# A new order of the mixer phase in a two-layer hybrid backbone, and one ScalarE table set for logarithm and exponential

**Profiler page.** How to read it: one execution, slowest core, us unless ns; L and a number is a source line. 1 busy time by engine, 2 the same in 40 slices (tenths; PEclk the granted TensorE clock), 3 DMA queues, 4 the chain that set the end, 5 groups by cost and what they waited for, 6 DMA issues and landing times.

```text
span 1631.8 us, 25771 instructions
## 1 busy us (share of the span) xinstructions
PE 1480.4 (91%) x10585; PEld 1051.8 (64%) x10585; DVE 417.1 (26%) x785; ACT 309.4 (19%) x551; POOL 43.0 (3%) x79
## 2 busy tenths in 40 slices
PE   3899878899999979999977969899999988999995
PEld 2686556676666646666656858676666656666663
DVE  1114301522222212222231161342222221222223
ACT  1133310211111101111112252211111110111111
POOL 3000000300000000000000000000000000000000
PEclk8899879999999999999999986999999999999997
DMA  9747899379999969999992400229999996999990
GB/s 315 243 148 235 268 329 334 109 308 412 422 422 421 409 254 389 420 421 421 421 320 86 147 32 4 103 95 389 418 422 422 420 406 243 410 423 421 417 403 26
DMA packets 146934, 502.03 MB, mean 308 GB/s; under 512 B 8764, under 2 KB 95040, under 8 KB 97600
## 3 DMA queue, kind: packets, MB, share of 16 engines
q1 hardware_dynamic: 144352, 496.38, 77.9%
q0 software_dynamic: 2528, 4.88, 1.0%
HBM read 499.49 MB, written 1.74 MB: 307 GB/s over the span
## 4 chain that ended last, share of the span: by engine, by line
PE 86%; SPq 4%; DVE 3%; DMA 3%; ACT 2%; issue 1%; POOL 0%; DVEq 0%; ACTq 0%
PE ps L1080 27%; PE ps L1107 14%; PE ps L1003 9%; PE ps L1010 8%; PE ps L658 4%; SPq L432 4%; PE ps L908 3%; PE ps L563 3%; DMA ring<-in_w_ada 3%; PE ps L665 3%; PE ps L608 2%; PE ps L842 2%; PE ps L978 2%; PE ps L1044 1%; PE ps L1061 1%
## 5 line engine op out<-in xcount | busy, mean ns | idle before, releaser
L1080 PE MATMUL ps<-ring,hslots 128*64 128x256 f32 x4096 | 453.1, 379 | 7.8 <-issue 5.9
L1080 PEld LDWEIGHTS ps<-ring,hslots 128*64 128x64 f32 x4096 | 297.4, 137 | 178.2 <-issue 43.1
L1107 PE MATMUL ps<-ring,hidT 128*64 128x512 f32 x1024 | 233.8, 598 | 0.0
L1003 PE MATMUL ps<-sel,h_hi 128*128 128x256 f32 x544 | 149.0, 307 | 3.8 <-DVE hslots L1683 3.8
L1107 PEld LDWEIGHTS ps<-ring,hidT 128*64 128x64 f32 x1024 | 67.8, 136 | 118.2 <-issue 109.6
L1003 PE MATMUL ps<-sel,h_lo 128*128 128x256 f32 x544 | 135.5, 282 | 0.0
L1010 PE MATMUL ps<-slotT,y_hi 128*128 128x256 f32 x528 | 130.0, 284 | 5.3 <-DVE y_lo L1722 5.3
L1010 PE MATMUL ps<-slotT,y_lo 128*128 128x256 f32 x528 | 130.0, 284 | 0.0
L1722 DVE SCALAR_TENSOR_TENSOR y_lo<-ps,gslot,y_hi 128x1024 fp32r<-128x1024 f32 x64 | 82.2, 1284 | 177.4 <-ACT y_hi L1359 177.4
L1003 PEld LDWEIGHTS ps<-sel,h_hi 128*128 128x128 f32 x544 | 103.1, 189 | 29.4 <-issue 24.6
L1706 DVE TENSOR_TENSOR hid<-ps,silu_g 128x256 f32<-128x256 f32 x64 | 27.2, 425 | 342.2 <-ACT silu_g L1348 342.2
(11 more groups left out here) (324 smaller groups left out, 1351.2 us busy)
## 6 DMA issues: line engine op xcount, KB each, us to landing
ring<-in_moe_w_gate SPq DMA_DIRECT2D x128, 1024.0 KB, 8.2
ring<-in_moe_w_up SPq DMA_DIRECT2D x128, 1024.0 KB, 9.9
ring<-in_moe_w_down SPq DMA_DIRECT2D x128, 1024.0 KB, 11.5
ring<-in_w_ada SPq DMA_DIRECT2D x48, 1024.0 KB, 11.9
ring<-in_w_in SPq DMA_DIRECT2D x18, 1024.0 KB, 10.3
ring<-in_w_out SPq DMA_DIRECT2D x8, 1024.0 KB, 7.7
ring<-in_sh_w_gate SPq DMA_DIRECT2D x2, 1024.0 KB, 7.3
ring<-in_sh_w_up SPq DMA_DIRECT2D x2, 1024.0 KB, 8.6
```

Source lines behind the costliest of these rows:

```text
L1003: m = mm(o, part[:, g, b * P:(b + 1) * P], sel01[:, buf, g, :], start=(n == 0), stop=(n == 3))
L1080: m = mm(ps[64 * e:64 * e + 64, 5, h * DE:(h + 1) * DE], hslots[:, buf, b, at:at + SLOTS], w[:, b, :], start=(b == 0), stop=(b == KB - 1))
L1107: m = mm(ps[64 * e:64 * e + 64, 6 + c, :], hidT[:, f, 64 * e:64 * e + 64], w[:, f, c * 512:(c + 1) * 512], start=(f == 0), stop=(f == 1))
```

**Timings so far.**

| | us |
|---|---|
| median of 3 runs | 1634.75 (1629.21 to 1634.9) |
| the profiled execution | 1633.62 |
| its span, first to last instruction | 1631.8 |
| PE busy | 1480.4 (91%) |
| DVE, ACT busy | 417.1, 309.4 |
| DMA, mean over the span | 308 GB/s |

**Computes.**

```
m  = silu(cond) @ w_ada + b_ada            # six vectors of 1024: shift, scale, gate, twice
h  = rmsnorm(x) * (1 + sc1) + sh1
u  = h @ w_in                              # 2,464 columns for four mixers:
     A  latent attention (q 256, kv 128, rotary key 32), 4 heads
     B  bidirectional gated recurrence HGRN2 (q, zf, zb, i, g; 256 each), chunks of 32
     C  grouped 2-D Fourier mixing and a 256 x 256 map
     D  grouped-query attention with sinks (q 256, k 128, v 128)
x  = x + g1 * (concat(A, B, C, D) @ w_out)
h  = rmsnorm(x) * (1 + sc2) + sh2
x  = x + g2 * (routed(h, top 6 of 64 experts, SwiGLU 256) + shared(h))
```

**Change tried.** It rewrites the order of everything outside the expert loop:

- The in-projection units come in the order ZF, ZB, HQ, G, I, Q, KV, SK, SQ, FN, into banks 2, 3 and 4 in turn. The first is run k-block by k-block, as the blocks of h come.
- A w_ada unit is now one k-block of 2048 columns (8 KB a partition), used alone by four matmuls of 512 columns. Section 0 runs ahead of layer 0's in-projection as before; sections 1, 2 and 3 run between layer 0's in-projection units and 4 and 5 between layer 1's (`ada_after`).
- Within each in-projection unit, between its two halves, PE does one piece of what used to follow (`middle`): cache transposes, flip, K's transposes (D's key is no longer made feature-major), latent means, KD's transposes, the state product, the rotation.
- ACT and DVE make the gate chain of mixer B during the in-projection, so that its products are ready ahead of the mixer phase. K for the four chunks now has buffers of its own (K0, K1, and xn for the other two).
- The mixer phase: query up-projection, Fourier 1, values, keys, Fourier 2, scores of D, Fourier 3, all within-chunk products, probabilities of D, scores of A, values of D, recurrence output, probabilities of A, head norm, the first projection products, values of A, the rest.
- ACT loads the set natural_log_exp_and_others at the start and after each layer's experts.
- Squares are made on ACT, block by block. The residuals after the out projection and after the experts, xn and h are made block by block, with a semaphore step for each. The next layer's vectors and first gain are made before the last scatter.
- The top-k of both groups is done in joint instructions. The shared down product runs ahead of the first gathers, which have three banks.
- x and the constants are waited for apart; GpSimd's layer loads wait for the first w_ada section; the scratch size of dynamic DMA is 8192.

The core of the diff:

```diff
-IN_UNITS = [(C_Q, 256), (C_KV, KVL + ROPE), (C_HQ, 256), (C_ZF, 256), (C_ZB, 256), (C_I, 256),
-            (C_G, 256), (C_FN, 256), (C_SQ, 256), (C_SK, 256)]
+IN_UNITS = [(C_ZF, 256), (C_ZB, 256), (C_HQ, 256), (C_G, 256), (C_I, 256), (C_Q, 256), (C_KV, KVL + ROPE),
+            (C_SK, 256), (C_SQ, 256), (C_FN, 256)]
...
+ADA_IN = ((1, 2, 3), (4, 5))
+ADA_STEP = ((0, 3, 6, 8), (0, 2, 4, 6, 8))
...
+def ada_after(l, j):
+
+    turns = len(ADA_STEP[l]) - 1
+    if not 0 <= j < turns * len(ADA_IN[l]):
+        return []
+    k, s = ADA_IN[l][j // turns], j % turns
+    return [(k, b) for b in range(ADA_STEP[l][s], ADA_STEP[l][s + 1])]
...
+            def ada(k, b):
+                c0 = (k % 3) * UNIT
+                load(UNIT_AT["ada", k, b], w_ada_v[k // 3, :, b:b + 1, c0:c0 + UNIT])
...
+            def ada_unit(k, b):
+
+                n = UNIT_AT["ada", k, b]
+                unit_full(pe, n)
+                for c in range(4):
+                    m = mm(ps[32 * c:32 * c + 32, ADA_BANK, :], scond[:, b, :], slot(n)[:, c * 512:(c + 1) * 512],
+                           start=(b == 0), stop=(b == ADA - 1))
+                used(m)
...
+                    if j == 0:
+
+                        bank = into(0)
+                        for b in range(KB):
+                            wait(pe, "h_ready", l, b + 1)
+                            wait(pe, "h_ready_lat", l, b + 1)
+                            for h in range(2):
+                                m = mm(ps[:, bank, h * TT:(h + 1) * TT], w[:, b, h * P:(h + 1) * P], hT[:, b, :],
+                                       start=(b == 0 and h == 0), stop=(b == KB - 1), skip_group_check=True)
...
                     used(m)
+                    for k, b in ada_after(l, j):
+                        if b == 0:
+                            pe.wait_ge(mod_taken, k)
+                        ada_unit(k, b)
...
+                wait(pe, "keys_zeroed", l, 1)
+                wait(pe, "qrot_used", l, 1)
+                wait(pe, "fn3_copied", l, 1)
+                for j in range(NCK):
+
+                    w = (j + 1) * CK if j < 2 else P
+                    for n in range(8):
+                        for r in range(2):
+                            m = mm(ps[0:w, AT_BANK[r][n // 4], (n % 4) * T + j * CK:(n % 4) * T + (j + 1) * CK],
+                                   Kt[j][64 * r:64 * r + 64, n, 0:w], Qt[64 * r:64 * r + 64, n, j * CK:(j + 1) * CK],
+                                   start=True, stop=True)
+                m.then_inc(S["at_done"][0], 1)
...
+            act.preload_act_table_set("natural_log_exp_and_others")
...
-                    sig(v.tensor_tensor(xn, xT[:], rstd[:].unsqueeze(1).broadcast_to([P, KB, TT]), ALU.mult), "xn_ready")
-                    wait(dve, "xn_ready", l, k + 1)
-
-                    for b in range(KB):
+
+                    def scaled(b):
+                        sig(v.tensor_tensor(xn[:, b], xT[:, b], rstd[:], ALU.mult), "xn_ready")
+
+                    def modulated(b):
+                        wait(dve, "xn_ready", l, k * KB + b + 1)
                         sig(v.tensor_scalar(hT[:, b, 0:T], xn[:, b, 0:T], gain[:, k, b, 0:1], mod[:, 3 * k, b, 0:1],
                                             ALU.mult, ALU.add), "h_ready")
+
+                    wait(dve, "rstd_done", l, k + 1)
+                    scaled(0)
+                    for b in range(1, KB):
+                        scaled(b)
+                        modulated(b - 1)
+                    modulated(KB - 1)
```

More of the change, by code:

```diff
@@ L71, with unit_plan, put @@
 N_IN = len(IN_UNITS)
-PAIR = 2 * SECT
+ADA = KB
 NSP = 3 * DEPTH
-U_ADA1 = 0
-U_IN = U_ADA1 + PAIR
-U_ADA2 = U_IN + N_IN
 N_OUT = D // 256
[L80 to L92, removed]
+OUT_BANK = (2, 3, 4, 1, 6, 0, 2, 3)
+OF_BANK = (2, 3, 4, 1)
+AT_BANK = ((6, 7), (0, 1))
+ADA_BANK = 7
+ADA_IN = ((1, 2, 3), (4, 5))
[6 more added lines that the diff above has]
+    return [(k, b) for b in range(ADA_STEP[l][s], ADA_STEP[l][s + 1])]
+def unit_plan():
+    at, n = {}, 0
+    def put(*key):
+        nonlocal n
+        at[key] = n
+        n += 1
+    for l in range(DEPTH):
+        if l == 0:
+            for b in range(ADA):
+                put("ada", 0, b)
+        for j in range(N_IN):
+            put("in", l, j)
+            for k, b in ada_after(l, j):
+                put("ada", k, b)
+        for j in range(N_OUT):
+            put("out", l, j)
+        for j in range(3):
+            put("shared", l, j)
+        at["experts", l] = n
+        n += 6 * NPAIR
+    return at
+UNIT_AT = unit_plan()
 R_N1, R_N2, R_QN, R_KVN, R_HGN = 0, 8, 16, 18, 19
@@ L104 @@
 STORES = 8
-ACT_LINKS = 6
-DVE_LINKS = 55
 CONSTS = {}
@@ L661, in token_major, with in_unit @@
-                def token_major(i, w):
-                    bank = into(i)
+                for b in range(KB):
+                    wait(pe, "squares", l, b + 1)
+                    sum_squares(5, b)
+                if l == 0:
+                    for b in range(ADA - 2, ADA):
+                        ada_unit(0, b)
+                    ada_turn(0)
+                def in_unit(j):
+                    unit_full(pe, UNIT_AT["in", l, j])
+                    w_ = IN_UNITS[j][1]
+                    return slot(UNIT_AT["in", l, j])[:, 0:KB * w_].rearrange("p (b n) -> p b n", b=KB)
@@ L1158, in _ @@
             for l in range(DEPTH):
-                chain.layer(l)
                 def copy(dst, src, name=None):
@@ new lines, in _ @@
+                for j in range(N_IN):
+                    bank = 2 + j % 3
+                    for k, b in ada_after(l, j - 1):
+                        if b == ADA - 1:
+                            ada_take(k)
+                    if j == J_SQ:
+                        wait(act, "k_turned", l, 1)
+                        copy(U[:, U_SK, 0:TT], ps[:, 5, 0:TT], "k_copied")
+                        wait(act, "lat_mean", l, 1)
+                        rsqrt(rsq[:], flat(prP[:]), B(6), "lat_rstd", l)
+                        wait(act, "kd_turned", l, 1)
+                        copy(flat(KDt[:]), B(0), "kd_copied")
+                    if j == J_FN:
+                        wait(act, "st_done", l, 1)
+                        copy(o_st[:], ps[:, 1, 0:256], "st_copied")
+                    unit_done(act, UNIT_AT["in", l, j])
+                    if j == 0 and l > 0:
+                        act.wait_ge(out_sem, l * 16 * STORES)
+                    if j == J_KV:
+                        copy(U[:, U_KV, 0:TT], ps[:, bank, 0:TT])
```

976 lines of the change are left out of this document (457 added, 519 removed).

**After the run.** Change in run time: -7.4%.

The changed kernel takes 1512.44 us (median of four, 1511.97 to 1514.39) beside 1632.98 for the kernel before on the same chip. The ratio is 0.9263, with a 95% interval of 0.9249 to 0.9277: some 120 us less. Forecast were 1534 us, 99.6 less. Direction, mechanism and range held; the time was 21.6 us too high. The profiled execution is the slowest of the four, 1514.39 us, 2 above the median, so a difference between two profiles and one between two medians can disagree by that much.

The account below looks back on a forecast made before the run. Outside the untouched, TensorE-busy experts, it saw w_ada load waits in layer 0 and serial latency in layer 1. Layer 0 -69.2, layer 1 -24.4 and tail -6.0 took 1633.6 to 1534 us; range 1505 to 1570.

Parts of the forecast that it names:

- the in-projection behind it: Layer 0's in-projection after its first unit: nine units plus adaLN, turns, moved mixer work and bubbles, 92.7 us.
- transition: Layer 0's last scatter to layer 1's first in-projection unit: block-wise adds, squares and sums end it at 859.1, -15.0 us.
- second norm and router, a layer: After the out projection: norm 3.3 us instead of 8.3, router waiting 5.5 for blocks instead of 4.03; -3.5 us a layer.
- gathers and shared products, a layer: Before the experts: the shared down product no longer waits between gathers for one bank, -1.1 us a layer.
- tail: After the last scatter: the same pipelining as between the layers, with no new product behind it, -6.0 us.
- Start: Up to layer 0's first in-projection unit: eight w_ada units land at 31.2 us, the unit ends at 44.0, -20.6 us.
- Cover by DMA: Layer 0's in-projection: the last w_in unit lands at 124.4 us, TensorE wants it at 129.7, 5 us of cover.
- Gate chain: Beside the in-projection: exponentials, logarithms, scan, differences and products, about 25 us, covered more than twice.
- Mixers and out projection: In each layer: 83 us of TensorE plus about 4 of stalls, 87 us; layer 1 took 110.0 before.
- rival (b): Mixer phase stays bound by serial latency, TensorE at half clock: 105 us a layer instead of 87, 1570 total; chance 0.17.
- rival (d): Short products between in-projection units hold TensorE at 1.2 GHz, doubling both in-projections: 1711 us; chance 0.04.
- Rival (c): ScalarE still switches tables at each Ln and Exp, eight or so loads on the path at 1.28 us: 1544; chance 0.07.

Follow-up runs that it names:

- Experiments 3, 4 and 5: The changed kernel with w_ada in 1 KB rows (1480.99 us, other numbers); all remaining w_ada in layer 0 (1525.14); constants later, without or with fewer early w_ada units (1512.53, 1513.83).
- experiment 2: The changed kernel with the transposes of D's softmax probabilities ahead of the within-chunk products, so TensorE waits for the softmax: 1536.93 us, ratio 0.9409.
- e4_no_preload: The changed kernel without the two lines that load the combined table set: 1523.4 us, ratio 0.9332.
- e9_late_ada: The changed kernel with most constants loaded behind the second w_in unit and fewer w_ada units in layer 0's first turns: 1513.83 us, ratio 0.9264.

**Why the prediction was right, and where a size was off.**

| step | forecast | measured |
|---|---|---|
| first in-projection unit of layer 0 ends | 44.0 | 45.9 |
| the in-projection behind it | 92.7 | 95.6 |
| layer 0's mixers and out projection | 87 | 73.2 |
| transition | -15.0 | -14.8 |
| layer 1's in-projection behind its first unit | 84.5 | 84.5 |
| layer 1's mixers and out projection | 87 | 76.6 |
| second norm and router, a layer | -3.5 | -3.9 and -3.7 |
| gathers and shared products, a layer | -1.1 | -1.3 and -0.8 |
| tail | -6.0 | -8.9 |

**Start.** Long rows did what I said (423 GB/s), and they came before I had them: I let the eight units begin only when x and the constants were in, and they are carried beside each other. But that is not what TensorE then waited for (start, length, instructions, on TensorE in after):

```profile
28.06 3.72 PE L638 MATMUL ps<-HX,cst 128*128 128x256 f32 x16
31.71 1.92 PE L604 MATMUL ps<-ring,scond 128*32 128x512 f32 x16
```

The sums of squares, which I had laid beside the loads, stand ahead of the section's last 16 products. These end at 33.6, where I wrote 32.1. From there to the first unit are 3.4 us (forecast 3), and the unit takes 8.8. I had also said that no wait for w_ada is over 3 us; one here is 3.9.

**Cover by DMA.** I counted 5 us of room for the last w_in unit. It was used up once, for 1.9 us at 50.5, just behind the first unit and not at the end; from there TensorE did not stop. Experiments 3, 4 and 5 show this stretch to be at the limit: whatever adds bytes or shortens rows in it appears as a wait.

**Gate chain.** No wait for it in either in-projection, as forecast: DVE and ACT have 22 to 24 us of work in 91 and 84.

**Mixers and out projection: the term that was mis-sized.** 87 us a layer were forecast, and 73.2 and 76.6 measured. I wrote 83 us of TensorE and 4 of idle time. Idle were 4.9 and 4.6; TensorE was busy 68.3 and 72.0. So rival (b), that the chain of latencies stays, is refuted, and the error is all in the busy time. Of the 83, 14 were the within-chunk products, for which I chose the s0 product's 0.12 us a record between bounds of 7 and 20. They took 5.6 and 8.1, at and even below my lower bound: 8.4 and 5.9 us. That row was 16 records at half clock. Where the products did run at half clock the row was near (the last 64 records in layer 1 took 6.43 us, 0.10 each), but half of the records belong to the products with fewer rows of output (32 and 64, not 128), which took 1.75 us, and layer 0 ran them all at full clock. The other 69 came out at 62.7 and 63.9, 6.3 and 5.1 less. I had taken them over from layer 1's old rows, at a mean clock of 0.81, and had only moved pieces out. The old stretch ran at half clock for 40 us (967.5 to 981, 988 to 1001.5, 1004.5 to 1018), the new one for 13 in layer 1 and 7 in layer 0, at mean clocks of 0.91 and 0.95. I priced rival (d), that the change might lower the clock, and never that it might raise it. What raised it stays open: that the filled idle time did is argued and not shown, since opening one of the gaps again in experiment 2 brought 3.7 us of busy time back in layer 0 and none in layer 1.

**Tables.** Rival (c) is refuted for this kernel: five loads in all, none on the chain between scatter and in-projection. But its price, plus 10, was within 1 us of what `e4_no_preload` measured, in part by luck: the eight loads are there, half of every first one is hidden, and a slower unit at the transition makes up for it. The Trainium skill (ScalarE: Activation LUTs, What ACT_TABLE_LOAD costs) states 2.66 us for a switch, a load of 1.28 with a drain behind it. The trace agrees with the load and shows no drain on the chain: rstd starts at 775.58, 0.01 us behind the load from 774.29.

**The clock in the in-projection.** Rival (d) is refuted: 0.98 and 1.00.

**Transition, norm, tail.** Block-wise norms gave what was summed. The tail, from the start of the last scatter to the end of the span, is 18.8 us, where it was 27.7:

```profile
1493.77 2.18 PE ps L1009 x16
...
1500.52 0.42 ACT rstd L1382
```

Rstd begins 6.8 us behind the scatter, against 13.0: that is 6.2, my 6.0. Another 2.7 were won behind it, where I had counted nothing.

The sum of measured terms: layer 0's experts start at 254.0 in place of 333.0, and layer 1's 730.1 us later in place of 761.6. With the tail that makes 79.0 + 31.5 + 8.9 = 119.4, which is what the span lost (1631.8 to 1512.6). The rows of the table for layer 1 give 34.5 and not 31.5: layer 0's expert stage, which the change leaves alone, took 3.1 us longer, 512.9 for 509.8. The expert pair kept its 14.98 us. The 3.1 lie in the extra visit, where two groups of products take 10.22 and 8.74 us in after and 8.66 and 7.17 in `e9_late_ada`, with 10 us at half clock for 3. So in one stage the clock took 3 us from the forecast gain, and in the mixers it gave some.

**What to carry to other kernels.**

Where a serial chain on the other engines leaves a gap on TensorE, look for products that need only what is already there and put them into the gap, and count the gap's own length. Give the pieces that remain a price at either level of the clock, as an interval, and not only at the one that the old row shows. Before a difference of 3 or 4 us is read as the effect of an edit, compare busy time and clock of the stages that the edit leaves alone. Before moving an operation to an engine whose table loads now hide in a wait, count these loads as visible in part, and choose one set for the pair first.

**What the runs showed of the hardware.**

- At clock 1.00, 64 records of products of 64 rows by 32 columns took 1.75 us with row halves in turn, and 32 took 1.71 without.
- DMA at a share of 1.0 to 1.1 moved 423 GB/s in rows of 8 KB, and 348 to 359 in rows of 1 KB.
- A table load takes 1.28 us. ScalarE takes it ahead of the wait of the instruction that needs it (216.15, where the sums end at 216.88), so it is hidden as far as ScalarE is idle before its input comes, and the second load of a pair, right behind the logarithm, is seen in full.
- The same 128 records in the same order took 5.6 us at a mean clock of 0.98 and 8.1 at 0.65. The clock fell from 1.00 to 0.50 inside them in one case and behind them in the other, with TensorE busy in both; a whole mixer phase took 73.2 or 76.6 us by it. What sets the moment stays open.
